# Gated scan: the masked products of seven levels summed in TensorE's output accumulation in place of a VectorE reduction

### What does this kernel compute?

```python
tri = jnp.tril(jnp.ones((HG_CHUNK, HG_CHUNK), dtype=bool))[:, :, None]

def step(state, inp):
    qb, kb, vb, lfb = inp
    b = jnp.cumsum(lfb, axis=2)
    diff = b[:, :, :, None, :] - b[:, :, None, :, :]
    decay = jnp.where(tri, jnp.exp(jnp.where(tri, diff, 0.0)), 0.0)
    attn = jnp.einsum('bhtd,bhsd,bhtsd->bhts', qb, kb, decay)
    o = jnp.einsum('bhts,bhsv->bhtv', attn, vb) + jnp.einsum('bhtd,bhdv->bhtv', qb * jnp.exp(b), state)
    b_last = b[:, :, -1:, :]
    new_state = jnp.exp(b_last[:, :, 0, :])[..., None] * state + jnp.einsum('bhsd,bhsv->bhdv', kb * jnp.exp(b_last - b), vb)
    return new_state, o
```

### What does the change do?

DVE's reduction is gone. DVE's masking now gives the signal that PE waits for, and waits, as the reduction did, for the outputs of the chunk before. For each head PE multiplies the value tile by each of the seven masked levels in turn, all added up in the same PSUM region behind the state's term: 28 matmuls of that kind in a chunk instead of 4.

```diff
-    attn = st.sb("attn", [P, 2, CH])
...
                 for h in range(H):
                     mm(o_psum[:, h, :], state[:, h, :], qs[:, u, h, 6, :], start=True, stop=False)
-                    last = mm(o_psum[:, h, :], value[:, u, h * P:(h + 1) * P], attn[:, h % 2, :], start=False, stop=True)
+                    for l in range(7):
+                        last = mm(o_psum[:, h, :], value[:, u, h * P:(h + 1) * P], prod[:, h % 2, l, :], start=False, stop=l == 6)
                 last.then_inc(s["o_ready"], 1)
...
             def scores(n, u, i):
                 dve.wait_ge(s["products"], n + 1)
-                if not isinstance(n, int) or n >= 1:
-                    dve.wait_ge(s["attn_ready"], n)
+                dve.wait_ge(s["o_ready"], n + 1)
                 nc.vector.tensor_tensor(prod[:, :, :, :], ps[:, 4:6, :].rearrange("p h (l n) -> p h l n", l=8)[:, :, 0:7],
                                         core.c("decaylevel").rearrange("p (l n) -> p l n", l=7).unsqueeze(1)
-                                        .to_broadcast([P, 2, 7, CH]), ALU.mult).then_inc(s["masked"], 1)
-                dve.wait_ge(s["masked"], n + 1)
-                dve.wait_ge(s["o_ready"], n + 1)
-                nc.vector.tensor_reduce(attn[:, :, :], prod[:, :, :, :].rearrange("p h l n -> p h n l"), AX, ALU.add)\
-                    .then_inc(s["attn_ready"], 1)
+                                        .to_broadcast([P, 2, 7, CH]), ALU.mult).then_inc(s["attn_ready"], 1)
```

More of the change, by code:

```diff
@@ L1789, in gated_chunks @@
     prod = st.sb("prod", [P, 2, 7, CH])
-    attn = st.sb("attn", [P, 2, CH])
     kt = st.sb("kt", [P, 2, P])
     state = st.sb("state", [P, H, P])
-    names = ("decays_in", "value_in", "state_new", "summed", "span_exp", "q_ready", "k_ready", "raw", "k_end", "products", "masked",
+    names = ("decays_in", "value_in", "state_new", "summed", "span_exp", "q_ready", "k_ready", "raw", "k_end", "products",
              "attn_ready", "turned", "k_rows", "o_ready", "o_stored")
```

### What did one profiled run look like?

One profiled execution on the slowest core, in us unless ns is written; L12 is line 12 of the kernel. 1 busy time (PEld: TensorE's weight loads), 2 busy tenths in 40 slices (PEclk: granted clock), 3 DMA queues, 4 the chain that ended last, 5 costly groups with the idle time before them and its releaser, 6 DMA issues. The chain is left out here.

```text
span 6594.8 us, 97755 instructions
## 1 busy us (share of the span) xinstructions
PE 5581.3 (85%) x38340; PEld 4716.2 (72%) x38341; DVE 2832.7 (43%) x4361; ACT 2176.6 (33%) x3244; POOL 264.5 (4%) x318
## 2 busy tenths in 40 slices
PE   6955776859687969999796879769999999999994
PEld 4744764647564559999674645669889899999994
DVE  2695333431351335555314513334444455555444
ACT  2212114432222334444323223233333344444432
POOL 0120000000010000000001100010000000000001
PEclk8976988979787989999897879789999999999997
DMA  2110001121001055555310000644444455555544
GB/s 79 37 42 2 2 14 56 43 101 51 7 0 35 23 214 193 200 201 201 112 48 4 5 31 24 215 149 153 158 158 153 160 189 192 192 184 193 187 153 170
DMA packets 112174, 713.86 MB, mean 108 GB/s; under 512 B 12960, under 2 KB 16816, under 8 KB 70320
## 3 DMA queue, kind: packets, MB, share of 16 engines
q1 hardware_dynamic: 96208, 657.53, 27.4%
q0 software_dynamic: 9184, 28.49, 1.2%
q10 hardware_dynamic: 6528, 24.12, 0.9%
HBM read 639.42 MB, written 70.67 MB: 108 GB/s over the span
## 5 line engine op out<-in xcount | busy, mean ns | idle before, releaser
L2807 DVE TENSOR_TENSOR experts_low<-experts_raw,experts_high 128x1024 fp32r<-128x1024 f32 x678 | 810.6, 1224 | 1010.0 <-ACT experts_high L2736 1010.0
L2671 PE MATMUL ps<-experts_xs_high,experts_high 128*128 128x256 f32 (+1 forms) x3584 | 1038.3, 290 | 39.5 <-issue 38.0
L2671 PE MATMUL ps<-experts_xs_low,experts_high 128*128 128x256 f32 (+1 forms) x3584 | 1040.6, 290 | 0.0
L2671 PE MATMUL ps<-experts_xs_high,experts_low 128*128 128x256 f32 (+1 forms) x3584 | 1040.4, 290 | 0.0
L2671 PEld LDWEIGHTS ps<-experts_xs_high,experts_high 128*128 128x128 f32 x3584 | 681.1, 190 | 51.9 <-issue 42.6
L2736 ACT ACTIVATE experts_high<-experts_raw 128x1024 fp32r<-128x1024 f32 x678 | 687.8, 1049 | 63.6 <-DMA experts_raw<-experts 63.6
L2671 PEld LDWEIGHTS ps<-experts_xs_low,experts_high 128*128 128x128 f32 x3584 | 680.7, 190 | 9.3
L2671 PEld LDWEIGHTS ps<-experts_xs_high,experts_low 128*128 128x128 f32 x3584 | 680.9, 190 | 0.0
L2355 PE MATMUL ps<-dense_xs_parts,dense_high 128*128 128x256 f32 x2816 | 498.7, 280 | 3.8 <-DVE dense_xs_parts L2458 2.7
L2355 PEld LDWEIGHTS ps<-dense_xs_parts,dense_high 128*128 128x128 f32 x2816 | 436.4, 189 | 12.1 <-issue 4.6
L2663 PE MATMUL ps<-experts_high,experts_hid_high 128*128 128x512 f32 x1120 | 444.7, 397 | 0.0
(11 more groups left out here) (510 smaller groups left out, 9467.8 us busy)
## 6 DMA issues: line engine op xcount, KB each, us to landing
experts_raw<-experts SPq DMA_DIRECT2D x226, 1536.0 KB, 6.3
dense_raw<-dense SPq DMA_DIRECT2D x90, 1536.0 KB, 6.5
proj_raw<-w_in SPq DMA_DIRECT2D x41, 512.0 KB, 3.6
y_slot<-route_blank SPq DMA_DIRECT2D x15, 1152.0 KB, 20.1
out_proj_raw<-w_out SPq DMA_DIRECT2D x48, 256.0 KB, 2.7
proj_keys_raw<-w_in SPq DMA_DIRECT2D x20, 512.0 KB, 3.6
x_mixed<-x_out SPq DMA_DIRECT2D x16, 512.0 KB, 4.8
y_slot<-experts_y ACTq DMA_DIRECT2D x8, 1024.0 KB, 8.7
```

The lines of the kernel that those rows point to most:

```text
L2671: last = nc.tensor.matmul(ps[:, m, 0:width], w[:, u, m, c], x[:, k, 0:width], start=(k == 0 and i == 0), stop=(k == KD - 1 and i == 2))
L2807: nc.vector.tensor_tensor(low[:, v, t, :], raw[:, v % NR, t, :], high[:, v, t, :].bitcast(F32), ALU.subtract).then_inc(split, 1)
```

### How fast was the old version?

| what | value |
|---|---|
| time, median of 3 (lowest to highest) | 6610.12 us (6595.47 to 6615.07) |
| profiled execution: its own time, its span | 6596.5 us, 6594.8 us |
| PE matmuls | 5581.3 us busy, 85% of the span, x38340 |
| PE weight loads | 4716.2 us busy, 72%, x38341 |
| DVE | 2832.7 us busy, 43%, x4361 |
| ACT | 2176.6 us busy, 33% |
| masking, line 1928 | x32, median 1092 ns, from 1760.4 us on and up to 3757.9 us |
| reduction of the levels, line 1933 | x32, median 1690 ns |
| outputs' matmul with the matrix, line 1894 | 128 in f32, two records each (x256) |
| granted clock, layer two's scan, 1758 to 1945 us | 0.82, 1.00, 1.00, 1.00, 0.79, 0.81 in six stretches |
| granted clock, layer three's scan, 3578 to 3765 us | 1.00, 1.00, 1.00, 0.88, 0.71, 0.75 in six stretches |
| PE busy in the steady stretch 1854 to 1886 us | 28.28 of 32 us |
| DVE busy in the same stretch | 19.91 of 32 us |

### What was predicted before the run?

PE was taken to bound the scan's step: 173 us for added matmuls plus 22 us for slow clock less 23.5 us of PE's wait gave about +170 us, so 6778 us, with a range of 6735 to 6815 us.

### What happened to the run time?

The edit cost 1.4% of the run time.

| kernel | median | runs (lowest to highest) |
|---|---|---|
| before | 6603.5 us | 6595.47 to 6615.07 |
| changed | 6696.05 us | 6692.07 to 6707.63 |

The ratio is 1.0142, with a 95% interval of 1.0120 to 1.0164: the change makes the kernel slower, by 93 us. The forecast was 6778 us, in a range from 6735 to 6815 us: right side, too large by 82 us.

What follows compares the result with a forecast made beforehand.

Steps and rivals of the forecast that it cites:

- six more matmuls a head: In the scan's outputs on PE: 48 added records a step at 0.113 us, 5.4 us a step, 173 us over 32 steps.
- the wait for the reduction: PE's idle time ahead of the scan's outputs, 0.77 us a step, comes back: -23.5 us over 32 steps.
- the clock: Part of the scan runs at the 1.2 GHz level, making the added matmuls dearer: an estimate of +22 us.
- PE bounds the step, and DVE's time is worth only PE's wait: In the scan, removing DVE's 1.69 us reduction returns only PE's 0.77 us of idle time a step, 23.5 us in sum.
- The price of a matmul with the same weights: In the scan's outputs, the repeated value tile is loaded anew each time, so each added record takes 0.113 us.
- An eighth of the steps as slow as before, at twice the price: In the scan, an eighth of the steps run at 1.2 GHz, where added matmuls cost double: +22 us.
- The strongest way to the other side: Added matmuls find weights in place and fit PE's waits; 54 us come back, 6556 us; chance of over 0.3% faster 0.02.
- Its milder form: The added matmuls' pace halves to about 0.056 us with the same weights: still about +70 us, or 6680 us.

### Why the kernel got slower, and why by half of what was forecast

The kernel got slower, 6696.05 us against 6603.5 us, because TensorE (PE) bounds the scan's step and got 48 more matmul records a step. Removing VectorE's reduction is a gain by itself, 70 us in the two scans, and the added matmuls cost 158 us there. A kernel without the reduction that multiplies one level in place of seven (it leaves six out of the output) shows the parts: its full-clock step is 10.91 us, against 11.87 us before and 16.28 us with all seven. So, counted in the two scans from the first to the last masking:

| part | forecast, all 32 steps | measured, both scans |
|---|---|---|
| six more matmuls a head | +173 us | 480.7 - 322.4 = +158 us (5.37 us a step) |
| the wait for the reduction | -23.5 us | -33 us (0.96 us a step) |
| the clock | +22 us | -37 us |
| sum | +170 us | +88 us |

The last step's outputs of each scan lie behind its last masking, so the measured column has 30 intervals for 32 steps. Two of them are the short last ones, in which there are no span sums: they hold 6 us of the 33 us (11.76 and 11.48 us before, 8.51 and 8.52 us with one level and no reduction), and a part of that is a short fall of the clock. The medians differ by 93 us and the profiled spans by 99.0 us.

**PE bounds the step, and DVE's time is worth only PE's wait: right, but the wait was taken too short.** The 1.69 us of the reduction had come back as 0.96 us a step, since PE works on the state's update meanwhile. The forecast took 0.77 us, the idle time that the timeline gives ahead of the outputs, which made its gain of 23.5 us too small by some 10 us. That idle time begins at the end of the last matmul; without the wait the next one starts earlier than that end, in the pace of the pipeline: the outputs started 1.90 us behind the start of the update before, and 0.96 us after.

**The price of a matmul with the same weights: right.** The profile of the kernel before counts as many weight loads as matmuls, and the forecast took 0.113 us for each record with the repeated value tile loaded anew. The changed kernel has 1536 more weight loads, one for each added record; its 14 records of one head run at 0.11 us each, and 48 of them take 16.28 - 10.91 = 5.37 us. The pace goes by the columns loaded: the products of queries and keys (line 1872), which move 64 columns like the outputs but load 64 and not 128, start 53 records in 2.96 us, 0.056 us each. The records of the state's update, which load 128 columns and move 128, have the pace of the outputs (8 loads take 0.97 us, the last of them 0.19 us). The Trainium skill, "TensorE: Matmul & The Clock Gate", section "LDWEIGHTS (loading the stationary operand)", gives columns / 1.2 in ns, an estimate of 107 ns for 128 columns. The trace agrees within 5% at 2.4 GHz, where records with 128 loaded columns follow each other in 112 ns (the row of one load says 192 ns, so they overlap); at 1.2 GHz the same records followed each other in 0.21 us.

**An eighth of the steps as slow as before, at twice the price: wrong.** This is the step of the forecast that failed, with 22 us on one side in place of 37 us on the other: 59 us of the 75 us by which the forecast growth (168 us over the 6610.12 us known then) was above the measured one (93 us). It took the share of slow clock as a property of the stage that the change would leave alone. But before, 7 of 30 steps took 16.6 to 18.3 us instead of 11.87 us, because the granted clock fell to 1.2 GHz just behind PE's wait for the reduction, in the outputs or early in the span sums that follow them. The change removed this wait, and both scans ran at 1.00 from the first to the last masking. Three comparisons show that the wait is the cause:

- The kernel before with three useless matmuls a step inside the wait has a step of 11.89 us (11.87 us before), no slow step, and takes 6562.16 us against 6599.11 us: 37 us faster.
- With the same three matmuls behind the wait it takes 6619.56 us, and six steps are slow.
- The changed kernel with the reduction and its wait put back takes 6839.0 us, 143 us more than without: 30 us of waits and 113 us of slow steps. The added work doesn't hold the clock up where the wait is there.

The Trainium skill, "TensorE: Matmul & The Clock Gate", section "What's actually happening", says that "the default state is throttled, and activity releases the throttle". The filled wait agrees with it: activity of no use bought 37 us.

What stays open is how often a wait is followed by a fall. Four kernels had waits of about 0.76 us a step, each with another of 0.76 us that ended 1.1 us ahead of it: with steps of 11.87, 12.55, 11.90 and 17.26 us they had 7, 6, 3 and 11 slow steps, and lost 37, 34, 15 and 113 us. Most such waits were followed by no fall. Before the change the clock held for ten steps and fell at the same step in both layers; no run here shows why.

**The strongest way to the other side: rightly held unlikely.** It was that the added matmuls find their weights in place and fit into PE's waits, for 6556 us. They found neither free weights nor free time. Its milder form, a pace halved to 0.056 us and about 6680 us, came within 16 us of the measured time, but by luck: the pace stayed at 0.11 us, and the clock made the difference.

### What carries over to other kernels?

Where one engine bounds a stage, an operation of another is worth only the wait that it causes, and moving it onto the bound costs in full, here 5.37 us a step for 0.96 us. Matmuls that move fewer columns than they load, here 64 and 128, are priced by the load, and the same weights used again are paid again. The share of slow clock is no constant of a stage: look at what PE does just ahead of a fall, and ask whether the change takes that wait away or makes one. Where a wait is what lets the clock fall, filling it can be the cheaper change: here it gave 37 us.

### What was not expected of the hardware?

Two waits of about 0.76 us in a step of 11.87 us were enough for PE's granted clock to fall to 1.2 GHz in 7 of 30 steps, and one fall made a step 4.8 to 6.4 us longer: six to eight times the wait itself. With one of the two waits gone or filled it fell in none of the first 28 of the 30 steps, in each of three kernels (changed, one level without the reduction, wait filled). In the last step of each scan it fell with the wait filled too, where PE sat idle for 2.00 us.
